# Three turns of v moved into the first head of a DeltaNet kernel, a row turn read one silu earlier, buffers of silu(v) assigned anew

## The edit

The turns of v for heads 5, 6 and 7 and their copies leave the place after the last qkv tile and go into the first head: turn 5 after the fill C0, turns 6 and 7 after the fills X0 and X1, each ahead of the "a" exponents; on ScalarE their copies follow the fill T and the two "y" exponents. TensorE's second turn of the rows is written into the loop, after turn 4; ScalarE's copy of it comes ahead of the silu of the last tile instead of behind it. silu(v) of heads 4 to 7 lies in `ktok`, `scrb0`, `scrb1`, `zs` instead of `scrb0`, `scrb1`, `ktok`, `zs`, and the first head's fill T, which writes `ktok`, waits for turn 4.

```diff
-        sqb = [scrb[0][:], scrb[1][:], flat(ktok), zs]
+        sqb = [flat(ktok), scrb[0][:], scrb[1][:], zs]
...
                     v_turn(i - 19)
-                if i == 22:
-                    row_turn(1)
-            row_turn(0)
-            for h in (5, 6, 7):
-                v_turn(h)
+                if i >= 22:
+                    row_turn(23 - i)
...
                 fill(h, "C0")
+                if h == 0:
+                    v_turn(5)
                 for g in range(2):
                     kk(h, g)
                     exponent(h, g, "y")
                     if h > 0:
                         scan_v(h - 1, g)
                     fill(h, ("X0", "X1")[g])
+                    if h == 0:
+                        v_turn(6 + g)
                     exponent(h, g, "a")
...
                 elif i == 23:
                     row_out(1)
-            row_out(0)
-            for h in (5, 6, 7):
-                v_out(h)
+                    row_out(0)
...
                 if name == "T":
+                    if h == 0:
+                        q.wait_ge(*vt_mm.at(4))
...
                 fill(h, "T")
+                if h == 0:
+                    v_out(5)
                 for g in range(2):
                     exponent(h, g, "y")
+                    if h == 0:
+                        v_out(6 + g)
                     exponent(h, g, "a")
```

## The computation

```python
x = x + 0.5 * g1 * _swiglu(_modulate(_rmsnorm(x, p['norm_ffn1']), sh1, sc1), ...)
# mixer
proj = u @ p['w_in']
qkv = jax.nn.silu(_conv_rows(qkv, p['dn_conv_w'], n_rows))
qkv = qkv.reshape(b, t, 3, DN_HEADS, DN_HEAD_DIM).transpose(2, 0, 3, 1, 4)
q = _l2norm(qkv[0]) * (DN_HEAD_DIM ** -0.5)
k = _l2norm(qkv[1])
v = qkv[2]
beta = jax.nn.sigmoid(b_raw)
g = -jnp.exp(a_log) * jax.nn.softplus(a_raw + dt_bias)
o_f, s_f = _gated_delta_chunked(q, k, v, g[0], beta[0], s0_f)       # per head, chunks of tokens
o_b, s_b = _gated_delta_chunked(flip(q), flip(k), flip(v), ...)     # backward direction
...
x = x + g2 * mix
x = x + 0.5 * g3 * _swiglu(_modulate(_rmsnorm(x, p['norm_ffn2']), sh3, sc3), ...)
```

## The kernel as it stood

| | |
|---|---|
| time, median of 3 runs | 1205.61 us (1204.68 to 1206.20) |
| profiled execution, its own time | 1204.67 us |
| its span on the slowest core | 1203.1 us (cores 1195.4 to 1203.1) |
| busy, of the span | PE 87%, DVE 52%, PEld 45%, ACT 41%, POOL 8% |
| chain that ended last | PE 67%, DVE 11%, ACT 9%, issue 8%, DMA 5% |
| SP queue's store x_s<-t_xT, 512 KB, to landing | 2.6 us (median of 8) |

### Profiler output for the unedited kernel

One profiled execution on the slowest core, in us unless ns is written; L12 is line 12 of the kernel. 1 busy time (PEld: TensorE's weight loads), 2 busy tenths in 40 slices (PEclk: granted clock), 3 DMA queues, 4 the chain that ended last, 5 costly groups with the idle time before them and its releaser, 6 DMA issues.

```text
span 1203.1 us, 21900 instructions; the slowest of 8 cores (1195.4 to 1203.1 us)
## 1 busy us (share of the span) xinstructions
PE 1047.9 (87%) x8001; PEld 547.4 (45%) x8134; DVE 623.0 (52%) x1087; ACT 493.7 (41%) x711; POOL 100.8 (8%) x210
## 2 busy tenths in 40 slices
PE   1399999999899678979888888889789999999996
PEld 0144444444444354646464554646344444444442
DVE  5411211123788476788787878787447531211123
ACT  3421111123898654647575665656310531111121
POOL 2100000000000111112020211111000000000000
PEclk9699999999999779989898989899999999999998
DMA  8998896452430315050524425040847267740002
GB/s 200 163 170 144 129 157 106 73 106 105 71 71 1 47 33 88 17 100 16 97 44 72 63 49 98 18 83 15 147 104 181 52 117 131 136 80 1 1 35 105
DMA packets 31879, 103.06 MB, mean 86 GB/s; under 512 B 5984, under 2 KB 15712, under 8 KB 24224
## 3 DMA queue, kind: packets, MB, share of 16 engines
q0 software_dynamic: 15840, 79.90, 40.1%
q1 hardware_dynamic: 15936, 21.76, 5.3%
HBM read 168.57 MB, written 12.58 MB: 151 GB/s over the span
## 4 chain that ended last, share of the span: by engine, by line
PE 67%; DVE 11%; ACT 9%; issue 8%; DMA 5%; SPq 0%; DVEq 0%; ACTq 0%; POOL 0%; another core or an unknown queue 0%; POOLq 0%
PE ps L404 25%; PE ps L446 13%; PE ps L583 10%; PE ps L759 2%; PE ps L805 2%; PE ps L389 2%; DMA t_ring<-w_ada 2%; PE ps L642 2%; DMA t_xT<-xT 2%; PE ps L650 2%; PE ps L631 1%; DVE t_scr L1243 1%; DMA sb<-t_arena 1%; ACT t_scr L901 1%; ACT t_arena L1005 1%
## 5 line engine op out<-in xcount | busy, mean ns | idle before, releaser
L404 PE MATMUL ps<-t_uT,t_ring 128*128 128x512 bf16 x1379 | 304.7, 381 | 7.8 <-ACT t_uT L863 5.7
L404 PEld LDWEIGHTS ps<-t_uT,t_ring 128*128 128x128 bf16 x1408 | 138.1, 98 | 173.1 <-issue 9.3
L583 PE MATMUL ps<-t_uT,t_ring 128*128 128x512 bf16 x668 | 176.7, 406 | 17.0 <-ACT t_arena L983 6.0
L1164 DVE TENSOR_TENSOR t_arena<-t_scrb,ps 128x1024 bf16<-128x1024 bf16 x38 | 46.4, 1221 | 218.4 <-PE ps L404 218.4
L446 PE MATMUL ps<-t_arena 128*128 128x512 bf16 x691 | 155.5, 379 | 0.9
L876 ACT ACTIVATE t_scrb<-ps 128x1024 bf16<-128x1024 f32 x38 | 38.9, 1023 | 222.6 <-PE ps L404 222.6
L823 ACT ACTIVATE t_scrb<-t_xT 128x512 bf16<-128x512 f32 x64 | 39.3, 627 | 180.5 <-DVE t_xT L1118 156.8
L583 PEld LDWEIGHTS ps<-t_uT,t_ring 128*128 128x128 bf16 x736 | 69.6, 102 | 93.6 <-issue 34.3
L1118 DVE SCALAR_TENSOR_TENSOR t_xT<-ps,t_modx,t_xT 128x512 f32<-128x512 f32 x48 | 36.0, 751 | 137.9 <-PE ps L446 124.7
L446 PEld LDWEIGHTS ps<-t_arena 128*128 128x128 bf16 x704 | 68.8, 98 | 82.5
L480 PE MATMUL ps<-t_uT,t_ring 128*128 128x512 bf16 x371 | 87.9, 384 | 2.0 <-ACT t_uT L836 1.1
(11 more groups left out here) (218 smaller groups left out, 1434.4 us busy)
## 6 DMA issues: line engine op xcount, KB each, us to landing
t_ring<-w_gu POOLq DMA_DIRECT2D x22, 1024.0 KB, 10.1
t_ring<-w_ada POOLq DMA_DIRECT2D x17, 1024.0 KB, 13.5
t_arena<-w_down POOLq DMA_DIRECT2D x16, 704.0 KB, 13.3
t_ring<-w_cxab POOLq DMA_DIRECT2D x8, 1024.0 KB, 17.8
t_ring<-w_qkv POOLq DMA_DIRECT2D x6, 1024.0 KB, 10.5
t_xT<-xT SPq DMA_DIRECT2D x8, 512.0 KB, 16.3
x_s<-t_xT SPq DMA_DIRECT2D x8, 512.0 KB, 2.6
t_ring<-w_zg POOLq DMA_DIRECT2D x8, 512.0 KB, 6.7
```

The costliest lines, as they stand in the source:

```text
L404: i = e.matmul(ps, lhsT=r[:, o:o + 128], rhs=uT[:, c, half * 512:(half + 1) * 512], start=(c == 0), stop=(c == 7))
L583: m_ = e.matmul(b, lhsT=r[:, part * 1024 + c * 128:part * 1024 + (c + 1) * 128], rhs=uT[:, c, cols], start=(c == 0), stop=(c == 7))
L1164: e.tensor_tensor(out=hT[:, ft, :], in0=scrb[ft % 2][:], in1=gu_pair(2 * ft + 1)[:], op=ALU.mult).then_inc(*hm.up((l, ft)))
```

## Timing with the edit

The kernel needs nearly the same time, 0.45% less.

The changed kernel is faster: the ratio to before is 0.9955, with a 95% interval of 0.9939 to 0.9970, which is 5.4 us less (3.6 to 7.4 us) on 1205.5 us. Executions in which the cores of one die had a lower TensorE clock and a longer time are left out of the ratio; the others took 1198.73 to 1201.50 us. The profiled execution took 1201.50 us, with a span of 1200.0 us on its slowest core, core 6.

The account below looks back on a forecast made before the run. Where the change acts, a chain with no engine full was taken to set the time; 5.2 - 1 - 1, or about 3.2 us, off 1205.6 gives 1202.4 us, with a range of 1199.5 to 1205.2.

Parts of the forecast that it names:

- The turn of k follows the row turn at once, 5.7 us earlier: On TensorE, the first head's turn of k starts at about 404.6 instead of 410.34, 5.7 us earlier.
- The first exponents 5.2 us earlier, with the stacks just not binding: TensorE's first exponents near 410.8 instead of 415.97, about 5.2 us gained; stacks land near 410.5, binding little or not.
- The earlier row copy brings the stack loads forward by 0.5 us: The last stack load, issued at 408.61 before, comes about 0.5 us earlier and lands near 410.5.
- X0 at the low clock costs about 1 us: First head's X0, formerly 1.90 us at high clock, may run at low; VectorE's work hides part, about 1 us lost.
- Turn 6 goes into a gap and turn 7 costs about 1 us: In the first head, turn 6 of v fills a gap; turn 7 delays the second "a" exponent by about 1 us.
- It lasts to the end, as each head starts where the one before ends: Across all heads, the gain of about 3.2 us should last to the kernel's end, giving 1202.4 us.

## Looking back

### Why the prediction was right, and what it mis-sized

Times below are counted from the row turn, which is TensorE's second turn of the rows. The turn of k is the first work of head 0, C0 and X0 are its first two dense fills, the first exponents are its first matmuls that read the stacks (eight small loads on the SP queue), and the first merge is the first matmul of its merge levels. Distances are medians of the eight cores.

The main cause: before, TensorE reached the first head through three turns of v, two of which waited for ScalarE's copy (1.72 and 1.26 us), all at the low clock, and the turn of k came 6.72 us after the row turn; after the change it comes after 0.85 us. The first exponents come 4.8 us earlier (7.25 instead of 12.01 us), 0.5 us of that is given back in the first head, and the first merge comes 4.1 us earlier (21.09 instead of 25.18 us). With ScalarE's row copy put back to its old place, so that little but the moved turns is left of the change, the first merge came after 20.98 us. The new buffers of silu(v) had no run of their own. The kernel is 5.4 us faster (ratio 0.9955, 0.9939 to 0.9970). The forecast was 3.2 us, at 1202.4 us, with a range of 1199.5 to 1205.2 that holds the result near its lower end; its mechanism was right and its sum too small.

- *The turn of k follows the row turn at once, 5.7 us earlier.* Right: 5.87 us.
- *The first exponents 5.2 us earlier, with the stacks just not binding.* 4.8 us; the stacks do bind. The sum had a slip here: 5.7 us less the 0.9 us for the one turn of v that stays ahead is 4.8 us, not 5.2, and the whole sum would have been 2.8 us. That this corrected 4.8 us is also what was measured is in part chance, since the sum holds no wait for the stacks. The first exponents stand 2.1 to 2.3 us behind the last load's issue on six cores and 3.4 to 3.5 us on the other two. With the exponents waiting for the first four of the eight loads alone, they came another 0.84 us earlier in the median.
- *The earlier row copy brings the stack loads forward by 0.5 us.* Wrong: nothing. The SP queue issues the eight loads one behind another, 0.64 to 0.81 us each, and the fifth begins 2.93 us after the row turn wherever the copy stands. With the row copy put back behind the last silu, the time to the first merge stayed (20.98 us against 21.09), and the ratio of 0.9967 (0.9955 to 0.9979) is not told apart from the changed kernel's.
- *X0 at the low clock costs about 1 us.* Wrong, and the largest error among the terms of the sum. X0 takes 1.90 us in both. The forecast carried the low clock of the old order to the same moment of the new one. But the clock came back earlier, 4.7 to 5.6 us after the row turn instead of 8.8 to 11.8: the low clock between row turn and first merge fell from 11.5 to 5.4 us. The risk was real all the same: with the row copy put back, the loads landed late on two of eight cores, the clock fell behind that wait, and X0 took 3.4 to 3.5 us there.
- *Turn 6 goes into a gap and turn 7 costs about 1 us.* Together they cost at most 0.5 to 0.7 us: the first exponents to the first merge took 13.17 us before and 13.71 to 13.86 us after.
- *It lasts to the end, as each head starts where the one before ends.* Right, and 1.8 us more came in heads 0 to 2, which nothing in the forecast covered and which is more than any error of its terms.

Of the 4.8 us at the first exponents, how much is the clock? In both kernels it fell ahead of the row turn; before, it then stayed low through the turns of v. The old order with matmuls of no use in the two waits between these turns brought the exponents to 9.49 us after the row turn, 2.5 us earlier than before, without a turn moved. With such matmuls in the waits ahead of the row turn as well, it kept the high clock and brought them to 9.09 us, 2.9 us earlier; that kernel was 0.21% faster than before (ratio 0.9979, 0.9969 to 0.9989). So more than half of what the change gains there is low clock, most of it low clock that lasted through the turns. The remaining 1.8 us are the order, and while the exponents wait for all eight loads it could hardly be more: the stacks land only then. The changed kernel still runs C0 mostly at the low clock (3.4 to 3.6 us instead of 1.9), and that costs it nothing, since the loads are not there yet. With its waits filled as well, C0 took 1.89 us, the exponents still came 7.44 us after the row turn, right behind the longer wait the clock fell and X0 took 2.4 to 3.5 us, and the first merge came after 22.14 us instead of 21.09; that kernel was 0.22% faster than before (ratio 0.9978, 0.9968 to 0.9988), not more than the filled old order. The Trainium skill, "TensorE: Matmul & The Clock Gate", section "What's actually happening", says that the throttled state is the default and that activity releases it. The trace agrees: over the 12 us from 404 to 416 us on the slowest core, the granted clock was 0.52 with the turns, 0.77 without them, and 1.00 in the old order with its waits filled.

The 1.8 us of heads 0 to 2 go with the clock too. Over 56 core traces of seven kernels, the time from head 0's first merge to head 3's follows the low clock in it at 0.27 us for each us (correlation 0.96; 20.5 to 34.5 us of low clock, 156.8 to 160.8 us). By that slope the medians of 32.4 before and 27.3 after are worth 1.4 of the 1.8 us. Three cores of the kernel before had the 27.3 us as well, and two of the changed kernel had 30.4; the medians of the other five kernels lie between 24.6 and 30.2. Whether the change itself causes the difference, or where its stretches of low clock happen to fall, is not settled; no run was made for it.

### What to carry to other kernels

A chain of short turns, each waiting for another engine's copy, costs more than its waits: here TensorE also stayed at the low clock through it, and the dense work behind it paid (C0 2.5 to 3.6 us instead of 1.9). Dense work that needs none of the turns belongs between them. Before the gain is summed, follow every input of the first instruction that moves up: here eight small loads on one queue set the new limit, and moving their source up by half a microsecond could not help while the queue itself was the bound.

### What the runs showed of the hardware

- In the kernel before and in the changed one the clock fell, on every core, within the 3.15 us wait ahead of the second row turn, 1.2 to 2.7 us before its first matmul. Ahead of that wait lay a turn of 0.6 us and another wait, of 2.40 us on some cores and about 1.27 us on others. With eight and ten matmuls of no use in these two waits the clock did not fall there.
- The length of the last wait alone does not tell whether the clock falls. Ahead of the first exponents it stayed high behind waits of 1.98 and 2.04 us (two cores of the changed kernel), fell behind 1.68 and 1.74 us (two cores with the row copy put back), and fell behind 3.1 to 4.5 us on all cores of the new order with its waits filled.
- The landing of the last stack load, from the start of its issue to the matmuls that read it, took 2.1 to 2.3 us on six cores of the changed kernel and 3.4 to 3.5 us on two, with the same loads. The Trainium skill, "DMA: Bandwidth & Descriptors", section "Anatomy of one DMA — SWDGE (gpsimd) path", gives a fixed cost of about 2.0 us for a DMA that GpSimd issues. These loads are issued by SP, so that figure is not theirs; the lower values lie near it.
- A DMA issue on the SP queue took 0.64 to 0.81 us, and the last four of eight in a row began 0.69 us apart (407.82 to 409.88 us on core 6 of the changed kernel).
